# Two transformer blocks on one core: norms by token, a decay formula without division, and moved steps

### What is the reference?

```python
def l2norm(t):
    return t * lax.rsqrt(jnp.sum(t * t, axis=-1, keepdims=True) + EPS)

def chunk_gated_delta_rule(q, k, v, g, beta):
    q = l2norm(q) * (Dk ** -0.5)
    k = l2norm(k)
    ...

def rglru_mixer(xb, gate, conv_w, conv_b, wa, ba, wx, bx, lam):
    xc = causal_dwconv(xb, conv_w, conv_b)
    r = sigmoid(xblk @ wa + ba)
    i = sigmoid(xblk @ wx + bx)
    log_a = -LRU_C * r * softplus(-lam)
    a = jnp.exp(log_a)
    mult = jnp.sqrt(-jnp.expm1(2.0 * log_a))
    h = lru_scan(a, mult * (i * xc))
    return h * gelu(gate)

def second_block(x, ...):
    h = rms_norm(x, pre_mix_norm)
    p = h @ w_in
    (q, k, v, z, b_gdn, a_gdn, lru_x, lru_gate, sgu_uv, sc_b, sc_c, sc_h) = _split(p, IN_SIZES)
    y_a = gdn_mixer(q, k, v, z, b_gdn, a_gdn, ...)
    y_b = rms_norm(rglru_mixer(lru_x, lru_gate, ...), grp_norm_w[0])
    y_c = rms_norm(sgu_mixer(sgu_uv, ...), grp_norm_w[1])
    y_d = rms_norm(short_conv_mixer(sc_b, sc_c, sc_h, sconv_w), grp_norm_w[2])
    y = concatenate([y_a, y_b, y_c, y_d]) @ w_out
    x = x + rms_norm(y, post_mix_norm)
    ...
```

### What does the change do?

- The norms of `q` and `k`: the sum of squares of each token and head becomes one column of a 128x8 tile instead of a full 128x1024 tile with every row alike. Root and reciprocal work on 128x8, and eight products against the identity spread the result over all partitions again.
- The decay factor of the recurrent mixer is formed from the tanh and the squared exponential, with a product where there was a reciprocal.
- The gate computation is cut in two, and its second half is issued two units later. Its small weights are loaded and split in the last layer before the block.
- Steps of the second block from the decay on move by up to four units; three chunks get other PSUM banks; high and low halves of the mixers' outputs are split at units 83 to 87.
- In the layers, the root of the convolution branch is issued ahead of the unit's attention steps, and the low halves of the attention output ahead of window sums.

```diff
-YB_TURN_AT, YB_LOW_AT = 74, 75
-WINDOWS_AT = (71, 72, 73, 75)
+YB_TURN_AT = YB_LOW_AT = 74
+WINDOWS_AT = (71, 72, 75, 76)
...
-OUT_ORDER2 = [4, 5, 6, 7, 8, 9, 10, 11, 0, 1, 2, 3, 12, 13, 14, 15]
-GATES_SPLIT_AT, GATES_MM_AT, GATES_AT = 7, 9, 10
+OUT_ORDER2 = list(range(KT))
+IN2_BASE = [0, 4, 2, 0, 4, 0, 4, 0, 4, 0, 4]
+WBA_AT = 28
+GATES_MM_AT, GATES_AT, GATES_DONE_AT = 9, 10, 12
...
-CONV_AT, SILU_AT, L2_AT = (27, 32, 44), (31, 36, 48), (32, 37)
-KK_AT, K_TURN_AT, KQ_AT, P_TURN_AT = 38, 39, 40, 41
+CONV_AT, SILU_AT, L2_AT, L2_ROW_AT = (29, 34, 46), (33, 38, 50), (35, 40), (36, 41)
+KK_AT, K_TURN_AT, KQ_AT, P_TURN_AT = 42, 43, 44, 45
...
+GDN_SPLIT_AT, LRU_SPLIT_AT, SGU_SPLIT_AT = 83, 84, 86
...
+            if u == RMS_AT:
+                act.wait_ge(s_rstd, 3 * l + 1)
+                root_of_sums(2, 7)
             for h in heads_at(TURN_AT, u):
...
-            if u == RMS_AT:
-                act.wait_ge(s_rstd, 3 * l + 1)
-                root_of_sums(2, 7)
-                next_table(ACT.Exp)
...
-                act.activation(f3(T1), f3(T1), ACT.Sqrt).then_inc(s_lsq, 1)
+                act.activation(f3(T1), f3(T1), ACT.Sqrt, scale=-1.0).then_inc(s_lsq, 1)
...
-                act.activation(f3(T2), quad(2), ACT.Sqrt, scale=1.0 if k else 128.0, bias=epsc if k else epsc_q).then_inc(s_l2r, 1)
+                act.activation(l2_root, PS[:, 6, 0:8], ACT.Sqrt, scale=1.0 if k else 128.0, bias=epsc if k else epsc_q).then_inc(s_l2r, 1)
...
-                link(dve.tensor_scalar(lru_r, f3(T1), -1.0, 1.0, ALU.mult, ALU.add))
-                link(dve.reciprocal(lru_r, lru_r))
-                dve.scalar_tensor_tensor(out=f3(T1), in0=f3(T1), scalar=-2.0, in1=lru_r, op0=ALU.mult, op1=ALU.mult).then_inc(s_lr, 1)
+                link(dve.tensor_tensor(lru_r, f3(T2), f3(T2), ALU.mult))
+                dve.scalar_tensor_tensor(out=f3(T1), in0=lru_r, scalar=1.0, in1=f3(T1), op0=ALU.add, op1=ALU.mult).then_inc(s_lr, 1)
...
-                dve.wait_ge(s_l2r, k + 1)
-                link(dve.reciprocal(f3(T2), f3(T2)))
-                dve.tensor_tensor(y, y, f3(T2), ALU.mult).then_inc(s_l2n, 1)
+                dve.wait_ge(s_l2r, 2 * k + 1)
+                if k:
+                    dve.wait_ge(s_l2m, 2)
+                dve.reciprocal(l2_inv, l2_root).then_inc(s_l2r, 1)
+            if u in L2_ROW_AT:
+                k = L2_ROW_AT.index(u)
+                y = (qh, kh)[k].rearrange("p h (t c) -> p t h c", t=NT)
+                dve.wait_ge(s_l2m, 2 * k + 2)
+                dve.tensor_tensor(y, y, pair(2).rearrange("p (t h) c -> p t h c", t=NT), ALU.mult).then_inc(s_l2n, 1)
...
-                long = u in (GATES_AT, LRU_A_AT, LRU_SCAN_AT) + L2_AT
+                long = u in (GATES_DONE_AT, LRU_A_AT, LRU_SCAN_AT)
...
-                for h in range(4):
-                    last = mm(quad(2)[:, h, :], ones, XL[:, h, :], True, True)
-                last.then_inc(s_l2m, 1)
+                for m in range(8):
+                    last = mm(PS[:, 6, m:m + 1], XL[:, m % 4, (m // 4) * P:(m // 4 + 1) * P], ones[:, 0:1], True, True)
+                last.then_inc(s_l2m, 1)
+            if u in L2_ROW_AT:
...
+                pe.wait_ge(s_l2r, 2 * k + 2)
+                each(2, lambda m: l2_inv[:, m:m + 1].to_broadcast((P, P)), lambda m: ident, s_l2m)
...
-                base = 4 * (c % 2)
+                base = IN2_BASE[c]
...
-                elif c:
-                    in2_done(pe, list(IN2)[c - 2])
+                elif c == 2:
+                    pe.wait_ge(s_lg, 2)
+                elif c > 2:
+                    in2_done(pe, list(IN2)[c - 3 if c < 5 else c - 2])
```

More of the change, by code:

```diff
@@ L102 @@
 BA = 2048
-OUT_ORDER2 = [4, 5, 6, 7, 8, 9, 10, 11, 0, 1, 2, 3, 12, 13, 14, 15]
-GATES_SPLIT_AT, GATES_MM_AT, GATES_AT = 7, 9, 10
+OUT_ORDER2 = list(range(KT))
+IN2_BASE = [0, 4, 2, 0, 4, 0, 4, 0, 4, 0, 4]
+WBA_AT = 28
+GATES_MM_AT, GATES_AT, GATES_DONE_AT = 9, 10, 12
 LRU_CONV_AT, LRU_MIX_AT, LRU_A_AT, LRU_SCAN_AT, LRU_SQ_AT, LRU_RMS_AT = 8, 13, 15, 17, 19, 21
-GCUM_AT, DECAY_AT, DECAY_T_AT, DECAY_EXP_AT, DECAY_MASK_AT = 22, 23, 24, 25, 26
-CONV_AT, SILU_AT, L2_AT = (27, 32, 44), (31, 36, 48), (32, 37)
-KK_AT, K_TURN_AT, KQ_AT, P_TURN_AT = 38, 39, 40, 41
[L110 to L114, removed]
+GCUM_AT, DECAY_AT, DECAY_T_AT, DECAY_EXP_AT, DECAY_MASK_AT = 22, 25, 26, 27, 28
+CONV_AT, SILU_AT, L2_AT, L2_ROW_AT = (29, 34, 46), (33, 38, 50), (35, 40), (36, 41)
+KK_AT, K_TURN_AT, KQ_AT, P_TURN_AT = 42, 43, 44, 45
+POWER_AT, PRODUCT_AT = [46 + 2 * r for r in range(5)], [47 + 2 * r for r in range(5)]
+V_TURN_AT, GATED_AT, WU_AT = 53, (53, 55, 54), 57
+STATE_AT, CHUNK_AT = (0, 61, 64, 67), (59, 62, 65, 68)
+GDN_SQ_AT, GDN_RMS_AT, GDN_TURN_AT, Z_AT = 69, 70, 71, 50
+SGU_GELU_AT, SGU_MEAN_AT, SGU_NORM_AT, SGU_U_AT, SGU_W_AT, SGU_MIX_AT, SGU_RMS_AT, SGU_TURN_AT = 56, 57, 60, 71, 69, 73, 74, 76
 SC_MUL_AT, SC_CONV_AT, SC_OUT_AT, SC_SQ_AT, SC_RMS_AT, SC_SPLIT_AT = 80, 81, 87, 88, 89, 90
+GDN_SPLIT_AT, LRU_SPLIT_AT, SGU_SPLIT_AT = 83, 84, 86
 def build(nc, a, out, stop=None):
@@ L211, in build @@
         sgu_yT, gdn_yT = lru_gate, qh
-        w_ba = scr(20536, KT, 8)
+        w_ba = XS[:, 4736:4736 + KT * 8].rearrange("p (a b) -> p a b", a=KT)
         state = scr(21560, 4, P)
@@ L251, in build @@
         o_ss, o_rms, o_rinv = SM[:, 64:72], SM[:, 72:80], SM[:, 80:88]
+        l2_root, l2_inv = SM[:, 108:116], SM[:, 120:128]
         vm, vv, vs, vr = (SM[:, 140 + 2 * i:142 + 2 * i] for i in range(4))
@@ L358, in second_rows @@
                 sp.dma_start(rows2[8:96, 4, :], a2("ffn_conv_b").rearrange("(n p) -> n p", p=P)).then_inc(s_rows2, 16)
+                sp.dma_start(w_ba, a2("w_in")[:, BA:BA + 8].rearrange("(k p) n -> p k n", p=P)).then_inc(s_rows2, 16)
+                sp.dma_start(a_log, a["gdn_a_log_2"].to_broadcast((P, 4))).then_inc(s_rows2, 16)
+                sp.dma_start(dt_bias, a["gdn_dt_bias_2"].to_broadcast((P, 4))).then_inc(s_rows2, 16)
             def layer_rows(l):
@@ L560, in high @@
                     act.activation(XT[:, OUT_ORDER2[i0 + i], 0, :], src[:, i, :], ACT.Copy, scale=g(i)).then_inc(s_y2h, 1)
-            if u == GATES_SPLIT_AT:
-                act.wait_ge(s_w2, 112)
-                act.activation(w_ba2[:, :, 0:8], w_ba, ACT.Copy).then_inc(s_wb, 1)
             if u == GATES_MM_AT:
@@ L630, in mixers2_act @@
                 k = L2_AT.index(u)
-                act.wait_ge(s_l2m, k + 1)
+                act.wait_ge(s_l2m, 2 * k + 1)
+                act.wait_ge(s_g, 1)
                 if k:
-                    act.wait_ge(s_l2n, 1)
-                act.activation(f3(T2), quad(2), ACT.Sqrt, scale=1.0 if k else 128.0, bias=epsc if k else epsc_q).then_inc(s_l2r, 1)
+                    act.wait_ge(s_l2r, 2)
+                act.activation(l2_root, PS[:, 6, 0:8], ACT.Sqrt, scale=1.0 if k else 128.0, bias=epsc if k else epsc_q).then_inc(s_l2r, 1)
             if u in (K_TURN_AT, V_TURN_AT):
@@ L704, in mixers2_act @@
                 link(act.activation(sgu_yT, quad(6), ACT.Copy))
-            if u == SC_OUT_AT:
+            if u == GDN_SPLIT_AT:
+                high(0, gdn_yT, lambda i: col(G2_GDN))
+            if u == LRU_SPLIT_AT:
                 act.wait_ge(s_cn, 1)
-                high(0, lru_xc, lambda i: col(G2_GRP + i))
-                high(4, sgu_yT, lambda i: col(G2_GRP + 4 + i))
-                high(8, gdn_yT, lambda i: col(G2_GDN))
+                high(4, lru_xc, lambda i: col(G2_GRP + i))
+            if u == SGU_SPLIT_AT:
+                high(8, sgu_yT, lambda i: col(G2_GRP + 4 + i))
             if u == SC_SQ_AT:
@@ L714, in mixers2_act @@
             if u == SC_RMS_AT:
-                act.wait_ge(s_l2m, 2)
+                act.wait_ge(s_l2m, 3)
                 root_of_sums(2)
@@ L808, in second_params @@
                     act.activation(PR[:, at:at + n], PS[:, r // 4, (r % 4) * P:(r % 4) * P + n], ACT.Copy).then_inc(s_par, 1)
+                act.wait_ge(s_rows2, 16 * 19)
+                act.activation(w_ba2[:, :, 0:8], w_ba, ACT.Copy).then_inc(s_wb, 1)
             def load_post_weight(gname_row):
@@ L907, in _ @@
             norm_in(2 * LB, G2_PRE, DEPTH * (U_LAYER // 4))
-            act.dma_start(w_ba, a2("w_in")[:, BA:BA + 8].rearrange("(k p) n -> p k n", p=P)).then_inc(s_w2, 16)
-            act.dma_start(a_log, a["gdn_a_log_2"].to_broadcast((P, 4))).then_inc(s_w2, 16)
-            act.dma_start(dt_bias, a["gdn_dt_bias_2"].to_broadcast((P, 4))).then_inc(s_w2, 16)
             act.wait_ge(s_bd, 2)
@@ L929, in _ @@
                     for t in range(NT):
-                        ins = act.activation(dst2[name][:, t, :], PS[:, 4 * (c % 2) + t, :], ACT.Copy, scale=rinv[:, t:t + 1])
+                        ins = act.activation(dst2[name][:, t, :], PS[:, IN2_BASE[c] + t, :], ACT.Copy, scale=rinv[:, t:t + 1])
                     ins.then_inc(s_freeN, 1)
@@ L1079, in low @@
```

(60 more changed lines are left out.)

### What does the profiler show before the change?

The page is one execution under the profiler, slowest core; times in us unless marked ns, Lnnn a source line. Parts: engine busy times, 40 slices in busy tenths (PEclk is TensorE's granted clock), DMA queues, the critical chain, the costliest instruction groups (busy, mean ns, idle before and its releaser), DMA issues.

```text
span 3401.4 us, 45756 instructions
## 1 busy us (share of the span) xinstructions
PE 3332.5 (98%) x17107; PEld 2830.2 (83%) x17107; DVE 2014.0 (59%) x2443; ACT 1656.9 (49%) x2045; POOL 0.2 (0%) x4
## 2 busy tenths in 40 slices
PE   8999999999999999999999999988999999999998
PEld 8888788888888988888888888888898888888887
DVE  5866644544444786664454444568555777777544
ACT  4565544444344556454444444454544655566443
POOL 0000000000000000000000000000000000000000
PEclk9999999999999999999999999999999999999999
DMA  6644566666666654556666666544355556655654
GB/s 217 179 124 150 179 189 188 190 187 189 206 193 191 186 166 119 168 179 187 191 190 187 189 204 196 174 137 130 114 159 191 159 182 186 193 182 181 216 192 161
DMA packets 268619, 603.59 MB, mean 177 GB/s; under 512 B 22120, under 2 KB 24653, under 8 KB 268493
## 3 DMA queue, kind: packets, MB, share of 16 engines
q1 hardware_dynamic: 261165, 592.32, 56.9%
q10 hardware_dynamic: 7328, 9.51, 0.9%
HBM read 599.66 MB, written 2.10 MB: 177 GB/s over the span
## 4 chain that ended last, share of the span: by engine, by line
PE 94%; DVE 3%; ACT 2%; issue 1%; ACTq 0%; DMA 0%; SPq 0%; DVEq 0%
PE PS L1858 92%; PE PS L1663 1%; PE PS L1642 1%; DVE WL L1320 0%; DVE x L1398 0%; ACT WH L749 0%; DVE T L1162 0%; PE PS L1960 0%; DVE SCR L1381 0%; PE PS L1609 0%; DVE SCR L1116 0%; DVE XT L1340 0%; ACT XT L771 0%; DMA WS<-in_w_in_dram 0%; DVE SCR L1057 0%
## 5 line engine op out<-in xcount | busy, mean ns | idle before, releaser
L1320 DVE TENSOR_TENSOR WL<-WS,WH 128x1024 fp32r<-128x1024 f32 x1120 | 1364.8, 1224 | 1187.5 <-ACT WH L749 1186.9
L749 ACT ACTIVATE WH<-WS 128x1024 fp32r<-128x1024 f32 x1120 | 1176.6, 1059 | 1499.7 <-PE PS L1858 1450.6
L1858 PE MATMUL PS<-WH,XT 128*128 128x512 f32 x4544 | 1400.7, 392 | 7.3 <-DVE XT L961 3.0
L1858 PEld LDWEIGHTS PS<-WH,XT 128*128 128x128 f32 x4544 | 853.4, 188 | 185.8 <-DVE WL L1320 4.4
L1858 PE MATMUL PS<-WL,XT 128*128 128x512 f32 x2272 | 856.0, 390 | 0.0
L1858 PE MATMUL PS<-XT,WH 128*128 128x256 f32 (+1 forms) x3200 | 832.2, 337 | 15.9 <-DVE XT L1340 8.5
L1858 PE MATMUL PS<-XT,WL 128*128 128x256 f32 x2304 | 651.3, 283 | 0.0
L1858 PEld LDWEIGHTS PS<-XT,WH 128*128 128x128 f32 x3200 | 548.4, 192 | 84.8 <-issue 14.2
L1858 PE MATMUL PS<-WH,HT 128*128 128x512 f32 x2112 | 568.0, 389 | 0.0
L1858 PEld LDWEIGHTS PS<-WL,XT 128*128 128x128 f32 x2272 | 427.4, 188 | 86.4
L1858 PEld LDWEIGHTS PS<-WH,HT 128*128 128x128 f32 x2112 | 396.2, 188 | 82.0
(11 more groups left out here) (266 smaller groups left out, 1145.5 us busy)
## 6 DMA issues: line engine op xcount, KB each, us to landing
WS<-in_w_in_dram SPq DMA_DIRECT2D x232, 512.0 KB, 3.7
WS<-in_w_gate_dram SPq DMA_DIRECT2D x176, 512.0 KB, 3.7
WS<-in_w_up_dram SPq DMA_DIRECT2D x176, 512.0 KB, 3.7
WS<-in_w_down_dram SPq DMA_DIRECT2D x176, 512.0 KB, 3.7
WS<-in_ffn_up_dram SPq DMA_DIRECT2D x176, 512.0 KB, 4.5
WS<-in_w_out_dram SPq DMA_DIRECT2D x96, 512.0 KB, 4.0
WS<-in_ffn_down_dram SPq DMA_DIRECT2D x88, 512.0 KB, 4.3
x<-in_x_dram SPq DMA_DIRECT2D x4, 512.0 KB, 5.7
```

The costliest lines, as they stand in the source:

```text
L749: act.activation(WH[:, i % RING, :], WS[:, i % RING, :], ACT.Copy).then_inc(s_hi, 1)
L1320: dve.tensor_tensor(WL[:, i % RING, :], WS[:, i % RING, :], WH[:, i % RING, :].bitcast(F32), ALU.subtract).then_inc(s_lo, 1)
L1858: return pe.matmul(o, w, r, start=start, stop=stop, skip_group_check=True)
```

### How long did it take before?

| | |
|---|---|
| median of 3 runs | 3406.37 us (3404.65 to 3410.67) |
| the profiled execution's own time | 3403.2 us |
| its span | 3401.4 us |
| TensorE (PE) busy | 3332.5 us, 98% of the span |
| VectorE (DVE) busy | 2014.0 us, 59% |
| ScalarE (ACT) busy | 1656.9 us, 49% |

### What happened to the run time?

Run time went down by 1.3%.

The changed kernel takes 3361.82 us (median of 4 runs, 3353.83 to 3367.45) against 3405.51 us for the kernel before on the same chip. The ratio is 0.9874 with a 95% interval of 0.9854 to 0.9894: faster by 36 to 50 us, with 43.7 us between the medians. The profiled execution has a span of 3362.3 us, 39.1 us shorter than before; what follows is told of these two spans.

What follows compares the result with a forecast made beforehand. TensorE, busy for 98% of the span, was taken to bound the kernel. Idle time 14 + clock 3 + layers 5 + earlier output splits 2 - added work 3 = 21 us saved, so 3385 us, 8 times in 10 between 3373 and 3398.

Steps and rivals of the forecast that it cites:

- The bound: Whole kernel: TensorE, busy for 98% of the span, sets the time; only its idle time, slow clock and added work count.
- 14 of 21.5 us in the input projection: Second block's input projection, a 150 us stretch: of TensorE's 21.5 us of idle time, 14 us were expected back.
- 5 of 7.1 us in the layers: Layers: of TensorE's waits for exponentials (4.1 us) and low halves (3.0 us), 5 us were expected back.
- the way to slower that the prediction named: Norms and delta-rule chain: four hand-offs each stall TensorE 6.4 us, only 14 us won, about 3421 us; slower had chance 0.05.
- The clock term: Second block's input projection: slow clock costs about 6 us (5% of 128.5 us busy); half returns, 3 us.
- the wide reciprocals of VectorE: Second block: 6.55 us each; TensorE waits 6.4 us for normalized keys behind one; both norms' become 128x8, a third is dropped.
- The gates' wait: Second block's input projection: TensorE waits 4.7 us ahead of the recurrent gates' products, their convolution behind a gate computation on VectorE.
- The added work: Second block's norms: sixteen broadcast products and sixteen one-column sums at 7 us replace eight products at 3.9 us; 3 us lost.

### Why was the prediction too small?

**Main cause.** In the stretches that it touched, the change took away all waits of TensorE but 0.3 us and opened no new one, and with the waits went the slow clock that followed them. In the second block's stage (from its first transposed tokens to those of the feed-forward network behind it) TensorE's idle time fell from 28.2 to 2.9 us (25.3 us); the work that stayed ran 8.3 us faster (busy time fell by 4.5 us though 3.8 us of work were added); that makes 25.3 + 8.3 - 3.8 = 29.8 us. The two layers gave another 9 us, 1.3 us more came at the program's start, where nothing changed, and the other stages differ by about 1 us the other way: 39.1 us between the two profiled executions. I predicted 3385 us, 21 us less; the medians differ by 43.7 us. The 4.6 us between these two are not explained; the last stage, which was not touched, varied by 9 us between profiles.

**The bound was right.** TensorE bounds the kernel and only its idle time, clock and added work count. Its busy share went from 98 to 99%, and the second block and the layers make up 38.9 of the 39.1 us. (The 8.3 us of faster work are what the busy time leaves once the added work is set against it; the clock, below, checks them.)

**The step that failed: how much of the idle time returns.** The prediction took 14 of 21.5 us in the input projection and 5 of 7.1 us in the layers. No row asked for that discount and no reason was given for it. All of the 21.5 and of the 7.1 us returned, and 2 us more of a wait that began ahead of the 150 us which the prediction looked at; none of the new hand-offs stalled. The added hand-offs of the norms are covered, because between the sums and the products that spread their result TensorE has a unit of projection to do. The timeline of TensorE, VectorE and ScalarE in the changed kernel at the second norm (between the lines TensorE runs projection products):

```profile
2324.72 1.84 PE L1880 MATMUL PS<-C,XL 128*128 128x1 f32 x16
...
2327.35 0.27 ACT L638 ACTIVATE SM<-PS,SM 128x8 f32<-128x8 f32 x1
2327.65 0.20 DVE L1164 RECIPROCAL SM<-SM 128x8 f32<-128x8 f32 x1 [1.56 <-ACT SM L638]
...
2329.29 1.95 PE L1880 MATMUL PS<-C,SM 128*128 128x128 f32 x16
...
2331.27 1.22 DVE L1169 TENSOR_TENSOR SCR<-SCR,PS 128x1024 f32<-128x1024 f32 x1 [2.33 <-PE PS L1880]
```

The sums end at 2326.6 us, root and reciprocal are done at 2327.9, and TensorE comes to the spreading at 2329.3 in its own time. For the same reason the way to slower that the prediction named (four hand-offs of 6.4 us each) did not occur.

**The clock term was mis-sized.** The prediction counted 6 us in 150 us of the block and took half, 3 us. The whole stage gave 8.3 us, and the layers, where it was put at nothing, 2 us. The stage's figure can be checked from the kernel before: in slices of 25 us from 2192.97 us on, the clock was below 1.00 in four, at 0.93, 0.93, 0.86 and 0.93, and a share of 0.35 x 25 us is 8.8 us of lost clock:

```profile
2217.97:2242.97 25.00, 22.22 (x159) 19.78 (x158) 12.99 (x25) 8.14 (x10) 0.00 (x0) 0.93 0.53 150
2242.97:2267.97 25.00, 20.34 (x145) 19.31 (x144) 12.11 (x26) 15.87 (x24) 0.00 (x0) 0.93 0.24 69
2267.97:2292.97 25.00, 21.10 (x169) 20.52 (x167) 22.83 (x18) 15.01 (x15) 0.00 (x0) 1.00 0.55 175
...
2342.97:2367.97 25.00, 17.12 (x110) 16.24 (x111) 16.07 (x17) 8.74 (x9) 0.00 (x0) 0.86 0.37 112
...
2542.97:2567.97 25.00, 22.79 (x128) 20.08 (x127) 17.70 (x24) 14.93 (x25) 0.00 (x0) 0.93 0.41 128
```

All four lie over a wait of TensorE, and in the changed kernel all slices of the stage are at 1.00, the 2.4 GHz level (a slice below 1.00 holds some time at the other level, 1.2 GHz). Not every wait took clock with it: the third line has 3.9 us of waits at 1.00, and the same short waits at the block's entry left the clock at 1.00 in six profiles and at 0.93 in two. With the gate computation uncut, and nothing else, a wait of 4.7 us and 2.4 us of slower products right behind it came back together, 7.2 us in all. Over the whole stage 25.3 us of waits came with 8.3 us of lost clock, a third on top. The Trainium skill's page "TensorE: Matmul & The Clock Gate", section "What's actually happening", says that the gate follows how busy the engine has been and that "activity releases the throttle"; the trace agrees, with 0.86 over 25 us that hold that wait of 4.7 us and 1.00 in the stage's slices that hold none.

**What carried it, part by part.** The prediction named the wide reciprocals of VectorE first. Put back one part at a time, and without 1.5 and 1.3 us of slow clock at the block's entry that no edit explains, the second block's stage grew by 7.2 us for the gate computation that VectorE had to sit out, 6.1 us for the norms, 3.9 us for three small loads on ScalarE's queue and 4.4 us for the decay formula. So the order of instructions (the gates and the loads, 11.1 us) brought as much as the arithmetic (10.5 us). The gates' wait was in the prediction; the small loads were not in the prediction at all, since their wait (2.8 us at 2225.9 us) shows as one for the low halves, three steps away from its cause. With all four put back together the stage grew by 22.1 us, and the moved steps still gave 7.6 us.

**The added work was right in size.** Estimated at 7 us for the new norm products against 3.9 for the old; measured 3.8 us for the one-column sums and 3.9 us for the added broadcast products (6.4 less 2.5), together 7.7 us. The size came out by luck: by width, as the estimate was reasoned, the one-column sums would cost next to nothing, but a one-column product took nearly as long as one of 128 columns.

**The layers.** With the layers' edits alone the two layers took 9.0 us less and the kernel 3393.6 us: the 7.1 us of waits in full, and 1.9 us of faster work. That last figure is a balance of clock, with 1.3 us won at the program's start and 1.5 us lost at the second layer's entry, neither by the edit. The stretch of 20 us in the first layer that was at 0.91 is at 1.00.

**What stays open.** The parts were taken back from the finished kernel, each profiled once, and an untouched stage between the blocks repeats within about 2 us, so the order of the four in size is not safe. That each new hand-off is covered by the work in front of it is read from the timeline; no run took that work away. Whether the PSUM banks matter was not tried alone, and why the last stage takes 748 or 757 us is not known.

### What carries over to other kernels?

When one engine bounds a kernel and idles in a few places, look for what stands in front of the late step on the other engine's queue: here a computation that sat out four table loads, and a handful of small loads, cost 11.1 us, as much as the wide reciprocals (10.5 us). Price a wait of TensorE by the granted clock of the stretch behind it as well, not by its length alone: here a third came on top. Compare single stages as well as whole times, as an untouched stage can move by more than the part under test. And if a step gets more hand-offs but each has a unit of independent work in front of it, charge only its instructions, and no discount for stalls that no row shows.

### What did the runs show of the hardware?

- Between 1 and 128 columns a product's width hardly mattered: 16 one-column instructions took 1.84 us, 16 of 128 columns 1.95 us, both with weight loads of about 190 ns. Narrowing the sums to one column saved VectorE and ScalarE work, not TensorE's (3.8 us, against 3.9 us for the old sums).
- A table load of ScalarE took 1.28 us, and the activation behind it began 0.02 us later. The Trainium skill's page "ScalarE: Activation LUTs", section "What ACT_TABLE_LOAD costs", has about 1283 ns for the load, which agrees, and about 1380 ns of drain for each switch; between the four loads and activations here no such time is seen, and the measurement decides.
- A reciprocal of 128x1024 took 6.55 us where a product of two such tiles took 1.22 us.
- Issuing a load of 2 KB held ScalarE's queue for 3.3 us when it followed one of 64 KB in small pieces, against 0.5 us for the next load of 2 KB.
- The stretch of long projections in the untouched last stage held 285 products in 50 us in some profiles and 290 in others, both at a clock of 1.00 with TensorE busy throughout.
